# Dummy matmuls at the start, later sample rows, other gates, and one matmul for most sums of squares, in a 4-layer decoder trunk on 8 cores

## The diff under test

Six things change. TensorE runs 96 matmuls of 128 columns on the ones matrix, into the last bank, before its first piece. The eight sample rows wait for weight loads 160 to 167 instead of 40 to 47. The gates of the first loads are chunk 0 of lane 0, and from load 3 on chunk 0 of lane 1. The stretch in which the sample lane has rank 2 begins with the projection bv of layer 1 instead of dn of layer 1 (EARLY), and SLAG is 50 instead of 60. In the norms other than m1, f2, m4 and the first pass's m0, the eighth square also goes to an SQ buffer and is added on VectorE, and one matmul on H chunk 7 makes the sum: 18 wide norms (of 32) and 6 of the 9 of the sample lane. The planner's duration of a pooling sum (rst) is 0.10 instead of 0.26, and that of a sum of squares follows its number of matmuls.

```diff
-SLAG = 60
+SLAG = 50
-EARLY = (("dn", 1), ("up", 2))
+EARLY_RANK = 2
+NWARM = 96
+TWO_SUMS = ("m1", "f2", "m4")
+EARLY = (("bv", 1), ("up", 2))
-GATES = ((0, 1, 0), (3, 3, 1))
+GATES = ((0, 0, 0), (3, 0, 1))
...
             if t == 2:
-                lands = 40 + c
+                lands = 160 + c
...
+    def one_sum(self, pi, name):
+
+        return name not in TWO_SUMS and not (pi == 0 and name == "m0")
...
+        one = self.one_sum(pi, name)
+        top = 7 if one else 6
...
-            elif c < 7:
+            elif c <= top:
                 last = self.dve("acc", key + (c,), self.wide(t, 0.60, 0.20), self.wide(t, 0.69, 0.29),
...
+        us = self.wide(t, 0.216, 0.06) * (1 if one else 2)
+        self.add("stat", key, "pe", us, lag=us + PE_LAG, after=[last, s], rank=0, takes="ps", signals=("grp",), t=t, top=top)
...
-            rst.append(self.add("rst", (pi, t, c), "pe", 0.26, lag=0.26 + PE_LAG, after=[q], behind=rst[-1:], rank=0,
+            rst.append(self.add("rst", (pi, t, c), "pe", 0.10, lag=0.10 + PE_LAG, after=[q], behind=rst[-1:], rank=0,
...
-            return 2 if p.pos < last_pos - SLAG or self.early[0] <= p.pos < self.early[1] else 5
+            if self.early[0] <= p.pos < self.early[1]:
+                return EARLY_RANK
+            return 2 if p.pos < last_pos - SLAG else 5
...
+            w.wait_ge("const", 1)
+            for _ in range(NWARM):
+                e.matmul(PS[:, NBANK - 1, 0:128], lhsT=ONES[:, :], rhs=ONES[:, :], start=True, stop=True)
...
-                    w.wait_ge("acc", O.count("acc", "acc", *p.key, 6))
-                    e.matmul(bank_of(p, n), lhsT=ONES[:, :], rhs=H[:, 6, t0:t0 + n], start=True, stop=False)
-                    w.wait_ge("sq", O.count("sq", "sq", *p.key, 7))
-                    e.matmul(bank_of(p, n), lhsT=ONES[:, :], rhs=H[:, 7, t0:t0 + n], start=False,
-                             stop=True).then_inc(S["grp"], 1)
+                    top = d["top"]
+                    w.wait_ge("acc", O.count("acc", "acc", *p.key, top))
+                    ins = e.matmul(bank_of(p, n), lhsT=ONES[:, :], rhs=H[:, top, t0:t0 + n], start=True, stop=top == 7)
+                    if top == 6:
+                        w.wait_ge("sq", O.count("sq", "sq", *p.key, 7))
+                        ins = e.matmul(bank_of(p, n), lhsT=ONES[:, :], rhs=H[:, 7, t0:t0 + n], start=False, stop=True)
+                    ins.then_inc(S["grp"], 1)
```

More of the change, by code:

```diff
@@ L237, in squares @@
         last = None
+        one = self.one_sum(pi, name)
+        top = 7 if one else 6
         for c in range(KC):
             s = self.act("sq", key + (c,), self.wide(t, 0.53, 0.22), self.wide(t, 0.63, 0.31),
-                         after=[src[c], old], rank=1 if c == 7 else 3, takes="sq" if 0 < c < 7 else None, signals=("sq",),
-                         c=c, t=t, name=name, pi=pi, src=src[c].kind, skey=src[c].key)
+                         after=[src[c], old], rank=1 if c == 7 else 3, takes="sq" if 0 < c <= top else None, signals=("sq",),
+                         c=c, t=t, name=name, pi=pi, src=src[c].kind, skey=src[c].key, top=top)
             if c == 0:
                 last = s
-            elif c < 7:
+            elif c <= top:
                 last = self.dve("acc", key + (c,), self.wide(t, 0.60, 0.20), self.wide(t, 0.69, 0.29),
                                 after=[last, s, both if c == 6 else None],
-                                rank=1 if c == 6 else 3, gives=(s,), signals=("acc",), c=c, t=t, pi=pi, name=name)
-        self.add("stat", key, "pe", self.wide(t, 0.43, 0.12), lag=self.wide(t, 0.43, 0.12) + PE_LAG, after=[last, s], rank=0,
-                 takes="ps", signals=("grp",), t=t)
+                                rank=1 if c >= 6 else 3, gives=(s,), signals=("acc",), c=c, t=t, pi=pi, name=name, top=top)
+        us = self.wide(t, 0.216, 0.06) * (1 if one else 2)
+        self.add("stat", key, "pe", us, lag=us + PE_LAG, after=[last, s], rank=0, takes="ps", signals=("grp",), t=t, top=top)
     def norm(self, pi, name, t, goff, where):
@@ L975, in act_program @@
                         dst = ACC[:, t0:t0 + n]
-                    elif c < 7:
+                    elif c <= d["top"]:
                         dst = SQ[d["place"]][:, 0:n]
@@ L1135, in dve_program @@
                     acc = ACC[:, t0:t0 + n]
-                    dst = acc if c < 6 else H[:, 6, t0:t0 + n]
+                    dst = acc if c < d["top"] else H[:, c, t0:t0 + n]
                     e.tensor_tensor(out=dst, in0=acc, in1=SQ[s.info["place"]][:, 0:n], op=ALU.add).then_inc(S["acc"], 1)
```

## The computation

```python
def trunk(x, conv_prev, pool_prev, ffn_prev, start_pos, ...):
    for i in range(DEPTH):                      # DEPTH = 4
        h = rmsnorm(x, g_mix[i])
        # kind 0 (layers 0 and 3): short gated convolution
        # kind 1 (layer 1): (u * (w_s @ rmsnorm(v))) @ w_out inside chunks of 128 tokens
        # kind 2 (layer 2): causal means over 2, 4, 8, 16 tokens, then a grouped projection
        x = x + y
        h = rmsnorm(x, g_ffn[i])
        y, st = conv_ffn(h, ffn_prev[i], ...)   # (silu(conv3(g)) * a) @ w_down
        x = x + y
    return rmsnorm(x, g_final), states...

def rmsnorm(x, g):
    y = x * lax.rsqrt(jnp.mean(x * x, axis=-1, keepdims=True) + EPS)
    return y * g
```

## Baseline

| | |
|---|---|
| median of 3 runs | 2701.35 us (2700.0 to 2702.66) |
| profiled execution: its time / its span | 2701.96 us / 2700.3 us |
| spans of the 8 cores | 2692.4 to 2700.3 us |
| TensorE busy | 2661.1 us, 99% of the span |
| VectorE / ScalarE / POOL busy | 1631.4 / 1272.3 / 390.3 us |
| matmuls | 14858 |
| waits of TensorE for the last sum of a norm | 19.3 us, 6 times |
| mean granted clock of the slowest core | 0.997 |

### Its profile

How to read it: one execution, slowest core, us unless ns; L and a number is a source line. 1 busy time by engine, 2 the same in 40 slices (tenths; PEclk the granted TensorE clock), 3 DMA queues, 4 the chain that set the end, 5 groups by cost and what they waited for, 6 DMA issues and landing times.

```text
span 2700.3 us, 46390 instructions; the slowest of 8 cores (2692.4 to 2700.3 us)
## 1 busy us (share of the span) xinstructions
PE 2661.1 (99%) x14858; PEld 1307.4 (48%) x14858; DVE 1631.4 (60%) x2757; ACT 1272.3 (47%) x3183; POOL 390.3 (14%) x750
## 2 busy tenths in 40 slices
PE   7999999999999999999999999999999999999998
PEld 3444444444544444444455555555564455555555
DVE  6666356653775456655767644776559654567644
ACT  3365224653564224643346632456447653246642
POOL 3111111111011111112011111111120111111110
PEclk9999999999999999999999999999999999999999
DMA  9645445545355555556544444444462344443443
GB/s 186 98 71 74 72 70 83 78 73 74 54 85 74 76 79 74 83 75 111 140 59 76 69 65 77 90 67 71 66 106 53 54 65 78 68 71 63 75 66 99
DMA packets 118651, 214.07 MB, mean 79 GB/s; under 512 B 13200, under 2 KB 31888, under 8 KB 118416
## 3 DMA queue, kind: packets, MB, share of 16 engines
q0 software_dynamic: 104256, 185.64, 46.6%
q1 hardware_dynamic: 14160, 25.46, 2.8%
HBM read 384.36 MB, written 12.29 MB: 147 GB/s over the span
## 4 chain that ended last, share of the span: by engine, by line
PE 95%; DVE 2%; DMA 2%; issue 1%; ACT 0%; SPq 0%; POOL 0%; DVEq 0%; ACTq 0%; POOLq 0%
PE PS L853 61%; PE PS L864 30%; PE PS L879 2%; DMA WR<-wstream 1%; DMA X<-xT 1%; DVE H L1145 1%; PE PS L935 1%; PE PS L922 0%; PE PS L888 0%; PE PS L870 0%; PE PS L872 0%; DMA X<-xsT 0%; DVE T L1174 0%; DVE X L1220 0%; SPq L1393 0%
## 5 line engine op out<-in xcount | busy, mean ns | idle before, releaser
L853 PE MATMUL PS<-H,WR 128*128 128x512 bf16 (+1 forms) x9280 | 1767.5, 348 | 9.0 <-DVE H L1145 3.9
L853 PEld LDWEIGHTS PS<-H,WR 128*128 128x128 bf16 x9280 | 833.2, 98 | 893.8 <-issue 22.4
L864 PE MATMUL PS<-IN,WR 128*128 128x512 bf16 (+1 forms) x4448 | 866.4, 347 | 0.2 <-issue 0.2
L1323 POOL DMA_DIRECT2D WR<-wstream x724 | 382.9, 534 | 2232.6 <-PE PS L853 1457.9
L864 PEld LDWEIGHTS PS<-IN,WR 128*128 128x128 bf16 x4448 | 395.5, 98 | 405.1 <-issue 0.4
L1252 DVE SCALAR_TENSOR_TENSOR T<-G,PV,T 128x512 f32<-128x512 f32 (+1 forms) x520 | 346.6, 670 | 393.3 <-ACT T L1012 346.9
L1009 ACT COPY G<-PS 128x512 f32<-128x512 f32 (+1 forms) x440 | 231.0, 525 | 359.8 <-PE PS L853 357.7
L1256 DVE SCALAR_TENSOR_TENSOR T<-G,PV,T 128x512 f32<-128x512 f32 (+1 forms) x520 | 342.9, 668 | 27.6 <-DVE T L1252 0.9
L1017 ACT ACTIVATE T<-T 128x512 f32<-128x512 f32 (+1 forms) x440 | 243.2, 565 | 227.3 <-DVE T L1256 221.4
L1272 DVE TENSOR_TENSOR IN<-PS,T 128x512 bf16<-128x512 f32 (+1 forms) x440 | 263.5, 608 | 113.0 <-ACT T L1017 81.9
L980 ACT ACTIVATE SQ<-X 128x512 f32<-128x512 f32 (+2 forms) x266 | 148.4, 564 | 379.6 <-DVE X L1226 331.3
(11 more groups left out here) (98 smaller groups left out, 782.0 us busy)
## 6 DMA issues: line engine op xcount, KB each, us to landing
WR<-wstream POOLq DMA_DIRECT2D x596, 256.0 KB, 4.3
WR<-wstream POOLq DMA_DIRECT2D x128, 224.0 KB, 3.7
yT<-X SPq DMA_DIRECT2D x32, 256.0 KB, 6.3
X<-xT SPq DMA_DIRECT2D x16, 256.0 KB, 8.4
IN<-xT SPq DMA_DIRECT2D x16, 256.0 KB, 7.6
STFS<-st_f SPq DMA_DIRECT2D x4, 352.0 KB, 5.0
o_fs<-STFS SPq DMA_DIRECT2D x4, 352.0 KB, 2.5
U<-st_p SPq DMA_DIRECT2D x1, 960.0 KB, 4.8
```

What stands on the lines that cost most here:

```text
L853: ins = e.matmul(bank_of(p, n), lhsT=wv[:, k, :], rhs=H[:, k, t0:t0 + n], start=k == 0, stop=k == KC - 1)
L864: ins = e.matmul(bank_of(d["first"], n), lhsT=wv[:, k - d["lo"], :], rhs=inner(d["pi"], d["i"], conv, t, k), start=k == 0, stop=k == d["nk ...
L1323: e.dma_start(out=WR[:, lo:lo + a].rearrange("p (a b) -> p a b", a=2), in_=wstream[src:src + 128 * a].rearrange("(p a b) -> p a b", p=128, ...
```

## Measured

The kernel needs nearly the same time, 0.31% less.

The changed kernel takes 2693.5 us (median of 7 runs, 2690.3 its fastest); against the kernel before, run beside it on the same chips, the ratio is 0.9969 with a 95% interval of 0.9958 to 0.9981, that is 8.4 us less (5 to 11). Forecast were 2689.5 us, 11.9 less, in a range of 2679 to 2699. All ratios here leave out disturbed runs of either kernel, except that those of experiments 7 and 9 still hold one long run of 2738 us each, without which they are 1.0006 and 0.9994. The spans of the profiled executions agree: a mean of 2697.0 us over the eight cores before, 2687.9 after.

A forecast was written before the change was run, and what follows sets the result against it. TensorE was taken as the bound. Columns -4.2, longer chain +0.8, sample rows -4.2, order -3.8 and start -0.3 sum to -11.7 us from 2701.35, rounded to 2689.5 us, range 2679 to 2699.

The forecast's parts named there:

- TensorE is the bound, time is columns and holes: Whole kernel: matmuls fill 2661.1 of 2700.3 us, so only fewer columns or fewer, shorter holes (low clock included) change time.
- Squares in one matmul, -4.2: In 18 wide and six sample-lane norms, one matmul instead of two saves TensorE 4.2 us, all of which counts.
- The chain's +0.8: One-matmul norms: the added VectorE addition lengthens the chain, costing 0.8 us in all, bounds 0 and +4.
- The sample rows, -4.2: Rows moved to loads 160 to 167: the hole near 126 us and its low clock go, 1.1 us hole left.
- The order of the sample lane, -3.8: Second pass: earlier rank 2 thins the crowd at the second pooling, removing its hole and low clock; bounds -7.6 and 0.
- nothing is the cost of the smaller planned price: Planner's price of a pooling sum, 0.10 for 0.26: no effect on time, since its matmuls stay.
- the ring of weights: SLAG 60 to 50 only lets this ring run 10 tiles fuller; it gets nothing, TensorE waiting 0.6 us for weights.
- The start, -0.3: Kernel start: dummies and new gates of the first loads together save 0.3 us, bounds -1.9 and +1.8.
- the 0.4 for them: Kernel start: the 96 dummies save 0.4 us through a higher clock in the first sums and projections.
- Gates: First weight loads: earlier weights end waits but may delay lane rows; taken as +0.1 us, bounds -1.0 and +1.8.
- B: Rival: the holes move along and only columns are saved, giving 2697.5 us; chance 0.22.
- C: Rival: the hurried sample lane starves TensorE in layer 1 through ScalarE steps, giving 2708.8 us; chance 0.07.

The follow-up runs named there:

- 7: Changed kernel with SLAG back at 60 and the new EARLY kept; ratio 1.0022 to the kernel before, 1.0006 without one long run.
- 9: Changed kernel with two matmuls in every sum of squares and the old EARLY and SLAG; ratio 1.0015 to the kernel before, 0.9994 without one long run.
- experiment 10: Kernel before with the one-matmul norms alone; ratio 1.0018 to the kernel before.
- 4: Changed kernel with the old EARLY (from dn of layer 1) and SLAG 60; ratio 1.0022 to the kernel before.
- experiment 3: Changed kernel with the sample rows behind weight loads 40 to 47 again; ratio 0.9980 to the kernel before.
- 2: Changed kernel with all sums of squares made in two matmuls again; ratio 0.9963 to the kernel before.
- 11: Kernel before with SLAG 50 and the new EARLY alone; ratio 1.0007 to the kernel before.
- 12: Changed kernel without dummies, with the old gates and two matmuls in every sum of squares; ratio 0.9961 to the kernel before.
- experiment 6: Changed kernel with 170 dummies instead of 96 and 52 more behind the first sum of squares; ratio 0.9968 to the kernel before.

## Review

### Why the prediction came out, point by point

- **TensorE is the bound, time is columns and holes:** right. The count of holes, clock and columns gives the 9.6 us of core 5. Its busy time fell by 6.9 us (2654.2 without the dummies), where about 4 was named: 4.2 of columns, the rest less time at a low clock.
- **Squares in one matmul, -4.2:** right as columns, missed as time. The chain's +0.8 was mis-sized: it measured 3.5 us under the new rank and 8 to 10 under the old (4.2 of columns, and still 3.9 to 4.9 slower in experiment 10, 6.1 between 9 and 4). The step that failed is "that shows only where TensorE already waits for a one-sum norm": with a chain longer by an addition the planned sequence put other lanes' pieces elsewhere, and under the old rank three holes of 2.0 us stand there, for banks, not at the sums. Under the new rank only 1.9 us of the 3.5 was located.
- **The sample rows, -4.2:** right, 3.0 to 3.9 in experiment 3, 5.3 on core 5 between before and after. No hole was left at the new place where 1.1 were allowed for. The cause given, full DMA engines at the old place, fits the 4.7 us from issue to landing that became 3.6, but no run changed the load alone; the clock's part came as forecast.
- **The order of the sample lane, -3.8:** the hole near 2090 fell from 3.7 to 1.8 us and its low clock went, -4.7 in its stretch (3.0 of holes are left, where under 2 was the sign), but 1700 to 1970 gave 2.8 back, and the net is near -2 on core 5. Of those 2.8, 1.4 is a wait of the hurried lane at the front of the weight stream. In the mean of the eight cores that stretch loses 0.5 us before, 1.8 to 2.2 with the new rank and two sums (2, 11 and 12) and 2.6 in the changed kernel, so most of it goes with the rank. As a cause the rank was wrong: alone it gains nothing. That "nothing is the cost of the smaller planned price" was the step that failed; the price is what makes the rank pay, 5 to 7 us, and the -3.8 came near for a reason that the prediction had set at zero. And SLAG was costed at nothing by the ring of weights, which was the wrong place to look: it sets how the sample lane's pieces fall in front of lane 1, worth some 9 us under the new norms.
- **The start, -0.3:** dummies too early and cold again, as weighed; the 0.4 for them is not there, nor by holding the clock. The 24 projections took 10.8 us where 9 or a little less was the sign. That a full clock could save at most 0.5 of them was too little, as four cores of experiment 6 were 1.2 to 2.7 us quicker over them; it is lane 1's sum behind them that takes the gain away. The first projections came 0.7 us later in the mean (16.8 to 17.5), within the bounds given. Gates: nothing.
- **Rivals:** B (the holes move along) is a part of the truth in 1700 to 1970; C's mechanism did not appear as a bound on ScalarE, 0.47 of the time before and after.
- **The sum** came within 3.5 us by luck. By the means of the experiments the whole is -9.3 for -11.7: columns and chain -0.7 for -3.4, rows -3.9 for -4.2, start +1.1 for -0.3, and what is left for order and price together is -5.8 for -3.8. The price, left out, made good about half of what chain and start missed.

### What to carry to other kernels

Where a planner writes the order of a kernel whose bound engine is full, price an edit twice: its own work, which can be counted, and the new sequence, which could not be summed from durations here and was worth up to 14 us. Test such parameters in pairs: new rank and one-matmul norms were each harmful alone, and rank and price paid only together at the second pooling. A saved matmul that lengthens the chain behind it was no gain here, where banks and VectorE's sequence decided when it could be used.

### What the runs showed of the hardware

After the dummies all eight cores show the lower clock, 0.50, from 16 to 24 us, although TensorE had been busy for 8 us without a break until about 4 us before its first sum. With 222 dummies the clock stayed at 1.00 over all 24 first projections on four cores, and nothing was gained. On core 5 of that run it fell to 0.63 over 20 to 24 us although TensorE had not waited for more than 0.31 us at a time since 1.4 us; its matmuls had come singly, 0.66 us apart, for the last 3.3 us before.

Holes and clock go together only loosely. Behind the hole of 3.7 us near 2090 in the kernel before, the clock fell on six of the eight cores and stayed at 1.00 on cores 2 and 3; behind that of 1.8 to 2.0 us in the changed kernel it fell on core 1 alone (0.74 over 4 us).

The sample rows of 64 KB took 3.4 to 6.5 us from issue to landing beside other loads at a DMA share of 0.71 over their issues (0.93 from 118 to 126 us), and 3.0 to 4.1 at 0.56.
